# Four key and four value buffers in the forgetting decode, and key pages issued by ScalarE in the stick-breaking decode

**Profiler page.** The page is one execution under the profiler, slowest core; times in us unless marked ns, Lnnn a source line. Parts: engine busy times, 40 slices in busy tenths (PEclk is TensorE's granted clock), DMA queues, the critical chain, the costliest instruction groups (busy, mean ns, idle before and its releaser), DMA issues. The chain is left out here.

```text
span 3576.2 us, 67659 instructions
## 1 busy us (share of the span) xinstructions
PE 3127.4 (87%) x25160; PEld 1967.8 (55%) x25160; DVE 1349.4 (38%) x2894; ACT 942.4 (26%) x1740; POOL 676.4 (19%) x1218
## 2 busy tenths in 40 slices
PE   6999999888899777799989999988879987778998
PEld 4556655555666455444455566555547654554443
DVE  3225155454424544211241350645453245432221
ACT  2012233433224333111020121434332243331110
POOL 0000033244110154200000000433441102441000
PEclk9999999888899799899989999999989998988999
DMA  5011101788310498710131011027881107885102
GB/s 171 28 35 36 41 20 34 243 292 289 117 52 1 145 314 289 252 58 11 47 98 32 25 35 54 5 75 266 286 305 53 43 2 240 299 286 180 56 30 73
DMA packets 164260, 439.84 MB, mean 123 GB/s; under 512 B 48865, under 2 KB 77186, under 8 KB 163938
## 3 DMA queue, kind: packets, MB, share of 16 engines
q1 hardware_dynamic: 107554, 245.34, 20.4%
q0 software_dynamic: 54208, 184.01, 14.8%
q10 hardware_dynamic: 2304, 7.87, 0.6%
HBM read 410.41 MB, written 26.65 MB: 122 GB/s over the span
## 5 line engine op out<-in xcount | busy, mean ns | idle before, releaser
L892 PE MATMUL ps<-W,xT 128*128 128x320 f32 (+7 forms) x5120 | 1492.6, 466 | 12.2 <-DVEq L496 11.5
L892 PEld LDWEIGHTS ps<-W,xT 128*128 128x128 f32 (+1 forms) x5120 | 857.6, 184 | 582.9 <-issue 292.7
L767 POOL DMA_DIRECT2D branch<-in_cache_fox_v_dram x464 | 238.5, 514 | 598.4 <-issue 553.4
L1154 PE MATMUL ps<-C,W 128*128 128x128 f32 x1280 | 230.1, 335 | 130.8 <-DMA W<-in_cache_fox_k_dram 56.3
L767 POOL DMA_DIRECT2D branch<-in_cache_sb_v_dram x464 | 245.2, 528 | 352.2 <-issue 310.8
L1154 PEld LDWEIGHTS ps<-C,W 128*128 128x128 f32 x1280 | 176.3, 171 | 219.6 <-issue 135.4
L1033 PE MATMUL ps<-branch 64*128 64x512 f32 (+7 forms) x480 | 211.6, 569 | 43.3 <-POOLq L496 19.9
L1154 PE MATMUL ps<-C,branch 128*128 128x128 f32 x1280 | 192.3, 291 | 56.5 <-DVE branch L2132 19.7
L1255 PE MATMUL ps<-branch 128*8 128x64 f32 x9600 | 179.6, 236 | 64.5 <-DMA branch<-in_cache_sb_v_dram 28.6
L1154 PEld LDWEIGHTS ps<-C,branch 128*128 128x128 f32 x1280 | 145.0, 147 | 139.8 <-issue 72.1
L1255 PEld LDWEIGHTS ps<-branch 128*8 128x8 f32 x9600 | 156.6, 100 | 88.5 <-DMA branch<-in_cache_sb_v_dram 32.0
(11 more groups left out here) (251 smaller groups left out, 3417.7 us busy)
## 6 DMA issues: line engine op xcount, KB each, us to landing
branch<-in_cache_sb_v_dram POOLq DMA_DIRECT2D x464, 160.0 KB, 5.1
branch<-in_cache_fox_v_dram POOLq DMA_DIRECT2D x464, 160.0 KB
W<-in_cache_sb_k_dram SPq DMA_DIRECT2D x248, 160.0 KB
W<-in_cache_fox_k_dram SPq DMA_DIRECT2D x248, 160.0 KB, 3.8
branch<-in_cache_sb_k_dram SPq DMA_DIRECT2D x240, 160.0 KB, 4.9
branch<-in_cache_fox_k_dram SPq DMA_DIRECT2D x240, 160.0 KB, 4.6
W<-in_w_in_dram SPq DMA_DIRECT2D x14, 1280.0 KB, 6.3
W<-in_w_in_dram SPq DMA_DIRECT2D x9, 1536.0 KB, 7.2
```

The source lines that it names most:

```text
L767: pool.dma_start(page_place(ringV[:, g % 2], p), page_of(cache, L, pg))\
L892: ins = pe.matmul(out, src[:, k, t * P:t * P + R], W[W_OF[seg]][:, k, a:z], start=(k == 0), stop=(k == kc - 1), **place)
L1154: ins = pe.transpose(ps[:, n % 2, m * P:(m + 1) * P], ringK[g % 2][:, at:at + P], ident)
```

**Starting point.**

| what | value |
|---|---|
| median of 3 runs | 3559.62 us (3559.24 to 3565.13) |
| the profiled execution's own time, its span | 3577.76 us, 3576.2 us |
| TensorE matmul busy | 3127.4 us (87%) |
| VectorE, ScalarE, GpSimd busy | 1349.4, 942.4, 676.4 us |
| mean DMA rate | 123 GB/s |
| chain that ended last | PE 28%, issue 7%, DMA 4%, SPq 2% |

**Computes.**

```python
k_past = cache_k[page_table]      # 8 sequences x 32 pages x 128 rows x 5 heads x 64, float32
v_past = cache_v[page_table]
# stick-breaking
z = q @ k.T * 64 ** -0.5
ln1m = where(k_pos < q_pos, log_sigmoid(-z), 0)
a = where(k_pos < q_pos, exp(log_sigmoid(z) + exclusive_reverse_cumsum(ln1m)), 0)
o_s = a @ v
# forgetting
s = q @ k.T * 64 ** -0.5 + c_q - c_k          # c: cumulative log forget values
o_f = softmax(where(k_pos <= q_pos, s, -inf)) @ v
```

**Patch.** In the forgetting decode ("fox") keys and values get four buffers each, partly in xT and W[0]; three key groups and two value groups of the first sequence are loaded before the attention has ended. Each key buffer has its own semaphore, and the last value groups go into freed key buffers. In the stick-breaking decode ("sb"), which keeps two buffers, ScalarE issues three of the eight pages of key groups 2 and 3 in every sequence after the first (four in the first, as before).

```diff
+BY_ACT_LATER = 3
-LAST_VALUES = {(SEQS - 2, 3): (0, 0), (SEQS - 1, 0): (1, 0), (SEQS - 1, 3): (0, 1)}
+LAST_VALUES = {"sb": {(SEQS - 2, 3): (0, 0), (SEQS - 1, 0): (1, 0), (SEQS - 1, 3): (0, 1)},
+               "fox": {(SEQS - 1, 3): (0, 0), (SEQS - 1, 2): (1, 0)}}
+EARLY_KEYS, EARLY_VALUES = (0, 1, 2), (0, 2)
...
+        ringK = {"sb": [spare[:, 0:PG8 * DA], in_branch[0]],
+                 "fox": [spare[:, 0:PG8 * DA], in_xT[0], in_xT[1], in_branch[0]]}
+        ringV = {"sb": in_branch[1:], "fox": [in_xT[2], in_branch[1], in_W0, in_branch[2]]}
...
             def load_k(L, kind, b, g, pages_of_group=PG8):
-                    sp.wait_ge(s["kt_ready"], b * 20 + 5 * (g - 1))
+                if kind == "sb" and not (is_first(b) and g < 2):
+                    sp.wait_ge(s["kt_ready"], b * BLOCKS + 5 * (g - 1))
+                if kind == "fox" and not is_first(b):
+                    sp.wait_ge(s["kt_ready"], b * BLOCKS + 5 * (g + 1) - BLOCKS)
...
             def decode_loads(L, kind):
-                load_k(L, kind, 0, 0)
+                early = (0,) if kind == "sb" else EARLY_KEYS
+                for g in early:
+                    load_k(L, kind, 0, g)
...
-                        load_k(L, kind, b, g)
+                        load_k(L, kind, b, g, PG8 - BY_ACT_LATER if kind == "sb" and g >= 2 else PG8)
...
+                    if kind == "fox":
+                        for g in range(GROUPS):
+                            if g not in EARLY_VALUES:
+                                issue_values(kind, 0, g)
+                        with pool.Fori(1, SEQS - 1) as b:
+                            for g in range(GROUPS):
+                                load_group(b, g, b * GROUPS + g + 1 - GROUPS)
+                        for g in range(2):
+                            load_group(SEQS - 1, g, (SEQS - 2) * GROUPS + g + 1)
+                        return
...
+                for g in EARLY_VALUES:
+                    issue_values("fox", 0, g)
                 phase_over(pool, ATT_F)
...
                     take_blocks(b, (4,))
-                    if is_first(b):
-                        bring_keys(2)
+                    if kind == "sb":
+                        bring_keys(2, b)
                     take_blocks(b, (5, 6, 7))
                     take_rows(b, 0)
                     take_blocks(b, (8, 9))
-                    if is_first(b):
-                        bring_keys(3)
+                    if kind == "sb":
+                        bring_keys(3, b)
...
-                bring_keys(1)
+                bring_keys(1 if kind == "sb" else 3)
```

More of the change, by code:

```diff
@@ L363, in step_program @@
         spare = W[1][:].rearrange("p k n -> p (k n)")
[L364 to L368, removed]
+        xT_flat = xT[:].rearrange("p k n -> p (k n)")
+        in_xT = [xT_flat[:, i * PG8 * DA:(i + 1) * PG8 * DA] for i in range(3)]
+        xT_rest = [xT_flat[:, 3 * PG8 * DA + i * 512:3 * PG8 * DA + (i + 1) * 512] for i in range(2)]
+        in_W0 = W[0][:, 2:KC, :].rearrange("p k n -> p (k n)")[:, 0:PG8 * DA]
+        in_branch = [branch[:, i * PG8 * DA:(i + 1) * PG8 * DA] for i in (0, 2, 3)]
+        ringK = {"sb": [spare[:, 0:PG8 * DA], in_branch[0]],
+                 "fox": [spare[:, 0:PG8 * DA], in_xT[0], in_xT[1], in_branch[0]]}
+        ringV = {"sb": in_branch[1:], "fox": [in_xT[2], in_branch[1], in_W0, in_branch[2]]}
+        kT_eight = [branch[:, PG8 * DA + n * 512:PG8 * DA + (n + 1) * 512] for n in range(5)] + \
+            [spare[:, PG8 * DA + n * 512:PG8 * DA + (n + 1) * 512] for n in range(SLOTS - 5)]
+        kT_d = {"sb": kT_eight + [W[0][:, g, :] for g in range(GROUPS)],
+                "fox": kT_eight + xT_rest + [W[0][:, g, :] for g in range(2)]}
         at = 4 * PG8 * DA
@@ L411, in step_program @@
         stored = {k: sem(f"stored_{k}") for k in ("sb", "fox")}
-        v_in = {k: [sem(f"v_in{i}_{k}") for i in range(2)] for k in ("sb", "fox")}
+        v_in = {k: [sem(f"v_in{i}_{k}") for i in range(n)] for k, n in (("sb", 2), ("fox", GROUPS))}
         phase_sem = sem("phase_sem")
@@ L468, in step_program @@
         dec = {}
-        other_kind = {"sb": ("fold_ready", "fold_out", "bias_ready", "den_ready"),
+        other_kind = {"sb": ("fold_ready", "fold_out", "bias_ready", "den_ready", "k2", "k3"),
                       "fox": ("soft_act", "sum_ready", "expo_ready")}
@@ L472, in step_program @@
             dec[k] = {n: sem(f"{n}_{k}") for n in (
-                "k0", "k1", "v_last0", "v_last1", "new_turned", "new_ready", "new_scored", "q_ready", "kt_ready",
+                "k0", "k1", "k2", "k3", "new_turned", "new_ready", "new_scored", "q_ready", "kt_ready",
                 "kt_act", "kt_dve", "scores_done", "rows_out", "z_turned", "z_drained", "fold_ready", "fold_out", "bias_ready",
@@ L584, in load_k @@
                 s = dec[kind]
-                if not (isinstance(b, int) and 4 * b + g < 2):
-                    sp.wait_ge(s["kt_ready"], b * 20 + 5 * (g - 1))
+                ring = ringK[kind]
+                n = g % len(ring)
+                if kind == "sb" and not (is_first(b) and g < 2):
+                    sp.wait_ge(s["kt_ready"], b * BLOCKS + 5 * (g - 1))
+                if kind == "fox" and not is_first(b):
+                    sp.wait_ge(s["kt_ready"], b * BLOCKS + 5 * (g + 1) - BLOCKS)
                 for p, pg in enumerate(page_numbers(mybir.EngineType.SP, b * PAGES + g * PG8, pages_of_group)):
-                    sp.dma_start(page_place(ringK[g % 2], p), page_of(cache, L, pg))\
-                        .then_inc(s[f"k{g % 2}"], 16)
+                    sp.dma_start(page_place(ring[n], p), page_of(cache, L, pg)).then_inc(s[f"k{n}"], 16)
             def decode_loads(L, kind):
@@ L595, in decode_loads @@
                 sp.wait_ge(proj_ready, TILES * (8 if kind == "sb" else 12))
-                load_k(L, kind, 0, 0)
+                early = (0,) if kind == "sb" else EARLY_KEYS
+                for g in early:
+                    load_k(L, kind, 0, g)
                 sp.wait_ge(phase_sem, 4 * ((ATT_S if kind == "sb" else ATT_F) + 1))
-                for g in range(1, GROUPS):
+                for g in range(len(early), GROUPS):
                     load_k(L, kind, 0, g, PG8 - BY_ACT)
@@ L602, in decode_loads @@
                     for g in range(GROUPS):
-                        load_k(L, kind, b, g)
-                for b, g in LAST_VALUES:
-                    place, use = LAST_VALUES[b, g]
+                        load_k(L, kind, b, g, PG8 - BY_ACT_LATER if kind == "sb" and g >= 2 else PG8)
+                for b, g in LAST_VALUES[kind]:
+                    place, use = LAST_VALUES[kind][b, g]
                     if use == 0:
-                        sp.wait_ge(s["kt_ready"], (SEQS - 1) * BLOCKS + 15 + 5 * place)
+                        turned_blocks = 15 + 5 * place if kind == "sb" else 5 * (place + 1)
+                        sp.wait_ge(s["kt_ready"], (SEQS - 1) * BLOCKS + turned_blocks)
                     else:
@@ L611, in decode_loads @@
                     for p, pg in enumerate(page_numbers(mybir.EngineType.SP, b * PAGES + g * PG8, PG8)):
-                        sp.dma_start(page_place(ringK[place], p), page_of(CACHE[kind][1], L, pg))\
-                            .then_inc(s[f"v_last{place}"], 16)
+                        sp.dma_start(page_place(ringK[kind][place], p), page_of(CACHE[kind][1], L, pg))\
+                            .then_inc(s[f"k{place}"], 16)
                 sp.wait_ge(s["scores_done"], SEQS * SCORES)
+                if kind == "fox":
+                    sp.wait_ge(s["v_used"], (SEQS - 2) * GROUPS + 3)
                 load_weights(L, "fq" if kind == "sb" else "out0")
@@ L758, in _, with issue_values @@
                 phase_over(pool, ATT_S)
+                def issue_values(kind, b, g):
+                    ring = ringV[kind]
+                    n = g % len(ring)
+                    for p, pg in enumerate(page_numbers(mybir.EngineType.Pool, b * PAGES + g * PG8, PG8)):
+                        pool.dma_start(page_place(ring[n], p), page_of(CACHE[kind][1], L, pg))\
+                            .then_inc(v_in[kind][n], 16)
                 def load_values(kind):
-                    cache = CACHE[kind][1]
                     def load_group(b, g, used=None):
                         await_dma(dec[kind]["v_used"], b * GROUPS + g + 1 if used is None else used)
-                        for p, pg in enumerate(page_numbers(mybir.EngineType.Pool, b * PAGES + g * PG8, PG8)):
-                            pool.dma_start(page_place(ringV[:, g % 2], p), page_of(cache, L, pg))\
-                                .then_inc(v_in[kind][g % 2], 16)
+                        issue_values(kind, b, g)
+                    if kind == "fox":
+                        for g in range(GROUPS):
[7 more added lines that the diff above has]
+                        return
                     with pool.Fori(0, SEQS - 2) as b:
@@ L1108, in decode @@
                 s = dec[kind]
```

(39 more changed lines are left out.)

**Forecast.** The prediction took TensorE to set the pace in both decodes, lacking mostly pages, with transfers not far from their limit. 3559.6 - 58 (forgetting waits) - 7 (stick-breaking) = about 3495 us, range 3462 to 3532.

**After the run.** Run time went down by 3.1%.

The changed kernel takes 3448.36 us (median of 4 runs, 3443.12 to 3459.04), against 3559.43 us of the kernel before (median of 4): a ratio of 0.9689, 95% interval 0.9662 to 0.9716.

What follows compares the result with a forecast made beforehand.

Steps and rivals of the forecast that it cites:

- TensorE short of forgetting pages: Forgetting decodes, two layers: TensorE idle 56.3 + 12.8 us for key pages and 17.6 us for values, 86.7 us in all.
- A part of the waits must come back as a full DMA: Forgetting decode: the other 59 groups, 77 MB, need about 249 us, so two thirds of 86.7 us, 58 us, are won.
- 17 us a layer from loading five groups early: Forgetting decode: four more groups, 4 x 1.31 MB, come in during the attention before, 17 us less per layer at 311 GB/s.
- 7 us from ScalarE's issues in the stick-breaking decode: Three pages moved from SyncE to ScalarE, which mostly waits for TensorE there: 7 us won of 37.1 us of key waits.
- The strongest way to a slower kernel: ScalarE's issues, 59 us, all delay copies; full DMA lets only some 40 us go: about 3578 us; chance of slower 0.05.

Runs made afterwards that it cites:

- the forgetting part alone: Changed kernel with the stick-breaking decode as before, SyncE issuing all pages of the later key groups: 3445.80 us, ratio 0.9668 to the kernel before.
- shallow keys: Changed kernel with only the key groups asked for two groups ahead, values four ahead: 3526.00 us, ratio 0.9893 to the kernel before.
- shallow values: Changed kernel with only the value groups asked for two groups ahead, keys four ahead: 3479.89 us, ratio 0.9764 to the kernel before.

**Why the prediction had the direction and missed the size.**

**What decides the result.** With four buffers a page group is asked for when the group four before it has been used, and it has landed before TensorE wants it. Before the change it was asked for when the group two before it had been used. With all four buffers and the early loads kept, but every request put back to two groups ahead, the kernel took 3556.88 us, a ratio of 0.9994 to the kernel before; the changed kernel's ratio is 0.9689. Asking earlier is the whole gain, as far as these runs resolve it (interval 0.9971 to 1.0017 without it).

**TensorE short of forgetting pages: right.** The prediction counted 86.7 us of waits for them over two layers. None is left after the change, and the two forgetting decodes went from 617.1 to 506.7 us.

The old cycle can be read off the timeline of the kernel before (start, duration, instruction): SyncE asks for a key group, and TensorE turns its first blocks.

```profile
1332.66 5.56 SPq L589 DMA_DIRECT2D W<-in_cache_fox_k_dram  x8
...
1342.44 2.91 PE L1154 MATMUL ps<-C,W 128*128 128x128 f32 x12 [3.28 <-DMA W<-in_cache_fox_k_dram]
```

From the request to the first use pass 9.8 us, 5.56 us of issuing and 4.2 us until the last page is there, and TensorE has only the one group between to work on: it idles for the last 3.28 us. After the change a sequence of four key groups takes 27.4 us (SyncE's requests for one buffer at 1306.15 and 1333.54 us), by which one group is an estimated 7 us of work and three groups about 20 us: one is too little for those 9.8 us, three cover them.

**"A part of the waits must come back as a full DMA": the step that failed.** The prediction took 311 GB/s, the rate in the middle of the old decode at a DMA share of 0.90, for nearly the limit. It put 249 us a layer on moving 77 MB, and so counted only two thirds of the waits, 58 us, as won. All 86.7 us were won. Even at 311 GB/s the step did not follow: without their page waits (41.6 and 45.1 us) the two old decodes are 263.1 and 267.3 us long, more than the 249 us. And the rate was no limit, but that of the requests: with every request put back to two groups ahead, and all else as in the changed kernel, it was 309 GB/s again from 1280 to 1320 us, against 392 GB/s with four. The DMA rates of 1280 to 1360 us in 40 slices of 2 us, first before:

```profile
GB/s 356 202 343 333 362 223 287 292 307 361 269 300 341 348 259 287 320 382 233 292 243 374 400 310 343 384 351 287 312 389 333 335 328 356 26 202 307 292 376 394
DMA packets 7286, 24.88 MB, mean 311 GB/s; under 512 B 2433, under 2 KB 2433, under 8 KB 7284
```

and after:

```profile
GB/s 423 410 402 387 353 410 376 297 297 374 407 410 412 415 420 417 410 415 415 389 300 300 320 369 392 410 415 292 318 382 338 369 410 412 420 405 412 428 405 415
DMA packets 8987, 30.70 MB, mean 384 GB/s; under 512 B 2994, under 2 KB 2994, under 8 KB 8987
```

Before, slices of 382 to 400 GB/s stand beside slices of 26 to 243. After, most stand above 400. The old profile thus held the counter-evidence in its peaks: a mean of 311 GB/s beside peaks of 400 is not a limit. At the 384 GB/s of after, 77 MB take an estimated 201 us a layer, less than the 216 us in which TensorE is busy in a new decode. The Trainium skill, DMA: Bandwidth & Descriptors, section Bandwidth, gives 425 GB/s for 16 MB streamed to one core alone; the slices after, up to 428 GB/s, agree. By that figure 77 MB take an estimated 181 us a layer.

This step alone would not have put the time outside the range: with all 86.7 us and the 7 us for ScalarE's issues taken off, the prediction's sum is 3466 us, inside its range of 3462 to 3532 us. The next term did.

**The clock: put at nothing without a reason, 32.6 us.** This step failed as well: the prediction took away waits and left TensorE's work as long as it was. The two forgetting decodes' matmuls were busy 465.1 us before and 432.5 us after, for the same instructions, at a mean granted clock of 0.89 and 0.87 before and 0.93 after; the middle of the decode went from 0.91 and 0.96 to 1.00, all at 2.4 GHz. With requests back at two groups ahead, busy time in the two layers was 229.7 and 233.5 us again, at 0.86 and 0.85. What the engine did before the clock fell can be seen behind the wait of 3.28 us above, in two stretches of 2 us of the kernel before (busy us of PE, PEld, DVE, ACT, POOL, granted clock, DMA share, GB/s):

```profile
1340.00:1342.00 2.00, 0.00 (x0) 0.00 (x0) 0.72 (x1) 0.00 (x0) 1.58 (x4) 1.00 0.99 333
1342.00:1344.00 2.00, 1.56 (x8) 1.57 (x8) 0.00 (x0) 0.41 (x1) 0.53 (x2) 0.54 1.02 335
```

TensorE stood idle for a page at a clock of 1.00, and the next 2 us ran at 0.54. The Trainium skill, TensorE: Matmul & The Clock Gate, section "Loop structure matters more than you think", has long DMA waits between matmuls as the pattern that drops the clock; this trace agrees, with 0.54 behind the 3.28 us wait. Waits for pages are not the only idle time that goes before such a fall: in the new decode TensorE was busy 1.2 of the 4 us from 1410 to 1414 us, and 1416 to 1424 us ran at 0.50 with no page wait left.

With both terms the two decodes come to 86.7 + 32.6 - 8.9 = 110.4 us less, where 8.9 us is what is left over, more waiting for other work; the medians of the kernels differ by 111 us.

**17 us a layer from loading five groups early: not borne out.** With four buffers but only one group loaded ahead, the decodes were 3.1 and 3.7 us longer than with five. As the transfers weren't the limit, fewer bytes in the decode bought only the first waits.

**7 us from ScalarE's issues in the stick-breaking decode: not seen in the waits, not resolved in the time.** With the forgetting part alone the kernel took 3445.80 us, with both 3448.36 us; the intervals of the two ratios to the kernel before (0.9626 to 0.9710 and 0.9662 to 0.9716) overlap, so these times can't tell 7 us. The reading that keys come sooner was right (page waits down 14.6 us in one decode), but not that ScalarE mostly has the time for it: it copies the key blocks, and TensorE's waits for those copies rose from 3.9 to 19.3 us. TensorE's idle time in that decode stayed at 65.6 us without the issues and 65.8 us with them. The Trainium skill, DMA: Bandwidth & Descriptors, section "Issuing engines are not separate DMA queues", says that issuing on several engines saves only the issue time of one sequencer; the trace agrees and shows the price on the other: 1.89 us for three pages.

**The strongest way to a slower kernel** joined both errors the other way, a full DMA and ScalarE's issues all on the path (3578 us). ScalarE's issues did lengthen TensorE's waits for its copies, but earlier keys paid for that. The DMA engines did become full, with a share of 1.00 in the middle of the decode, yet at 392 GB/s, and no wait for a page was left.

**What to carry to other kernels.**

Compare the time from a request to its use (here 5.6 us of issuing and 4.2 us of landing) with the work that lies between: if one buffer's work is shorter, add depth, and check with the finest slices of the DMA rate whether the mean is a limit or an average of full and empty. When waits of TensorE go, look at the granted clock of the same stretch and count the shorter work as well. Moving issues to an engine that another one waits for exchanges one wait for another; count both sides in the stretch itself.

**What the runs showed of the hardware.**

- A DMA share of 0.90 was not 0.90 of what the DMA engines can move: 305 GB/s there, 392 GB/s at a share of 1.00, 1.29 times as much at 1.11 times the share.
- A higher rate did not slow the single request: in the forgetting decode from 1250 to 1400 us the key pages landed 4.5 us after issue before and 4.4 us after (median), though the rate rose from 311 to 384 GB/s in the middle of it.
- The costs of shallow keys and shallow values add (43.7 + 14.1 us of decode length against 58.0 us for both, one profiled execution of each), though both share the DMA engines.
